# Reordering the steps of two pipelined normalisations in a two-block transformer kernel

## The edit

In `norms`, on VectorE and ScalarE, tiles 0 and 1 are handled in one loop, then tiles 2 and 3 together: both get their gain and post-norm variance before tile 2 is scaled. The second weight block of each seam (`late`) is worked in two halves, one after the squares of tile 2 or the scaling of tile 2, one after those of tile 3. ScalarE rounds tile 0 after the squares of the updated tile 1. GpSimd takes the roots in the matching order. The buffer `m_gained` is gone: the gain is made in place in `m_sb` and waits for the squares of these rows. The mask `tri` is made earlier on GpSimd. TensorE's transposes stand at other places among the products.

```diff
--- before.py
+++ after.py
@@ -139,8 +139,9 @@
 
 NORMS = [("pre0", t) for t in range(TT)]
 for _r in (1, 2):
-    for _t in range(TT):
+    for _t in (0, 1):
         NORMS += [(f"post{_r}", _t), (f"pre{_r}", _t)]
+    NORMS += [(f"{_n}{_r}", _t) for _n in ("post", "pre") for _t in (2, 3)]
 NORMS += [("ln", t) for t in range(TT)] + [("c", t) for t in range(TT)] + [("final", t) for t in range(TT)]
 NCOL = {n: i for i, n in enumerate(NORMS)}
 
@@ -219,7 +220,6 @@
         oT_hi, oT_lo = act_hi[:, 0:KD, :], act_lo[:, 0:KD, :]
 
         m_sb = view(0, TT, D)
-        m_gained = view(9216, TT, D)
         xn = view(4096, 2, D)
         junk = view(6144, D)
         sg = view(7168, 2, S)
@@ -457,12 +457,12 @@
 
                 nc.gpsimd.memset(biases[0:CHUNK, h % 4, BIAS_W - CHUNK:BIAS_W], NEG).then_inc(bias_ready, 1)
             reciprocal_roots("post1", "pre1")
-            reciprocal_roots("post2", "pre2")
-            pool.wait_ge(x_updated, 2 * TT)
+            pool.wait_ge(pv_done, U_FOX)
             nc.gpsimd.memset(tri, 1.0).then_inc(tri_made, 1)
             pool.wait_ge(tri_made, 1)
             nc.gpsimd.affine_select(out=tri[:, 0:P], in_=tri[:, 0:P], compare_op=ALU.is_ge, fill=0.0, base=0,
                                     pattern=[[1, P]], channel_multiplier=-1).then_inc(tri_made, 1)
+            reciprocal_roots("post2", "pre2")
             reciprocal_roots("ln")
             reciprocal_roots("c")
             pool.wait_ge(aconst_loaded, 32)
@@ -518,22 +518,20 @@
                     act.wait_ge(x_updated, TT * (r - 1) + t + 1)
                     sum_squares(name, t, x_sb[:, t, :])
 
-                squares_b(0)
-                squares_x(0)
-                squares_b(1)
+                for t in (0, 1):
+                    squares_b(t)
+                    squares_x(t)
                 round_xT(name, 0)
-                squares_x(1)
                 split(early)
+                round_xT(name, 1)
                 squares_b(2)
-                round_xT(name, 1)
-                split(late)
+                squares_b(3)
                 squares_x(2)
-                squares_b(3)
-                if r == 1:
-                    squares_x(3)
+                parts = split_parts(late)
+                step(parts, 2)
+                squares_x(3)
+                step(parts, 2)
                 round_xT(name, 2)
-                if r == 2:
-                    squares_x(3)
                 round_xT(name, 3)
 
             def attention(lo, hi, o_done):
@@ -938,39 +936,39 @@
                     nc.vector.tensor_tensor(xT_lo[part], xp[q % 4][:, :].rearrange("p (c s) -> p c s", s=P), xT_hi[part].bitcast(F32),
                                             ALU.subtract).then_inc(xT_split, 1)
 
-            def norms(r, src, add_b, gain_b, early, late):
+            def norms(r, add_b, gain_b, early, late):
 
                 post, pre = f"post{r}", f"pre{r}"
 
+                def gained_tile(t):
+                    add_b(t)
+                    gain_b(t)
+                    variance(post, t, D)
+
                 def update(t):
-                    variance(post, t, D)
-                    scale_rows(x_sb[:, t, :], src[:, t, :], post, t, x_sb[:, t, :], ALU.add).then_inc(x_updated, 1)
-
-                def scale(t):
+                    scale_rows(x_sb[:, t, :], m_sb[:, t, :], post, t, x_sb[:, t, :], ALU.add).then_inc(x_updated, 1)
+
+                for t in (0, 1):
+                    gained_tile(t)
+                    update(t)
                     variance(pre, t, D)
+                    if t == 1:
+                        split_xT(pre, 0)
                     scale_x(pre, t)
-
-                add_b(0)
-                gain_b(0)
-                update(0)
-                scale(0)
-                add_b(1)
-                gain_b(1)
-                update(1)
-                split_xT(pre, 0)
-                scale(1)
                 split(early)
-                add_b(2)
-                gain_b(2)
                 split_xT(pre, 1)
+                gained_tile(2)
                 update(2)
-                add_b(3)
-                gain_b(3)
-                split(late)
-                scale(2)
+                gained_tile(3)
+                variance(pre, 2, D)
                 update(3)
+                scale_x(pre, 2)
+                parts = split_parts(late)
+                step(parts, 2)
+                variance(pre, 3, D)
+                scale_x(pre, 3)
+                step(parts, 2)
                 split_xT(pre, 2)
-                scale(3)
                 split_xT(pre, 3)
 
             def attention(lo, hi, o_done):
@@ -1090,7 +1088,7 @@
                 begin_variance("post1", t)
                 gain_wo(0, t)
             split(FIRST["wo0"] + 3)
-            norms(1, m_sb, lambda t: None, lambda t: gain_wo(1, t), FIRST["wo1"] + 2, FIRST["wo1"] + 3)
+            norms(1, lambda t: None, lambda t: gain_wo(1, t), FIRST["wo1"] + 2, FIRST["wo1"] + 3)
 
 
             def add_down(h, t):
@@ -1103,9 +1101,9 @@
 
             def gain_down(h, t):
                 dve.wait_ge(gpost_loaded, 32)
-                dve.wait_ge(*freed(USE[f"down1{h}"] + t))
+                dve.wait_ge(sumsq_done, SCOL["post2" + "ab"[h], t] + 1)
                 part = slice(W * h, W * h + W)
-                nc.vector.tensor_tensor(m_gained[:, t, part], m_sb[:, t, part], g_post[:, part], ALU.mult).then_inc(gained, 1)
+                nc.vector.tensor_tensor(m_sb[:, t, part], m_sb[:, t, part], g_post[:, part], ALU.mult).then_inc(gained, 1)
                 dve.wait_ge(gained, TT * h + t + 1)
 
             def gated_chunk(f, i, turn=0):
@@ -1139,11 +1137,11 @@
                             if t < TT:
                                 add_down(0, t)
                             if t:
+                                begin_variance("post2", t - 1)
                                 gain_down(0, t - 1)
-                                begin_variance("post2", t - 1)
                         split(b + 4)
 
-            norms(2, m_gained, lambda t: add_down(1, t), lambda t: gain_down(1, t), FIRST["down11"] + 3, FIRST["down11"] + 4)
+            norms(2, lambda t: add_down(1, t), lambda t: gain_down(1, t), FIRST["down11"] + 3, FIRST["down11"] + 4)
 
 
             for t in range(TT):
@@ -1553,15 +1551,10 @@
                     step(mha, 1)
 
             token_major(FIRST["wo0"], USE["wo0"], (4, 4), W, oT_hi, oT_lo, heads_ready, last_heads)
-            token_major(FIRST["wo1"], USE["wo1"], (4, 4), W, oT_hi, oT_lo, after=transposes_at("pre1", {(0, 2, 3): 0, (1, 2, 2): 1}),
+            token_major(FIRST["wo1"], USE["wo1"], (4, 4), W, oT_hi, oT_lo, after=transposes_at("pre1", {(0, 2, 3): 0, (1, 2, 1): 1}),
                         order=((0, 0), (1, 0), (0, 1), (1, 1), (0, 2), (0, 3), (1, 2), (1, 3)))
 
 
-            def last_transposes():
-                transpose_tile("pre1", 3)
-                yield
-
-            third_tile = last_transposes()
             for half in range(2):
                 tok = slice(S // 2 * half, S // 2 * half + S // 2)
                 for i in range(2):
@@ -1576,10 +1569,10 @@
                         tiles_ready("pre1", TT)
                     for c in range(2):
                         if half == 0:
+                            if i == c == 1:
+                                transpose_tile("pre1", 3)
                             open_bank(e + c)
-                        last_tile = half == 0 and i == c == 1
-                        feature_chunk(b, e + c, c, KD, xT_hi, xT_lo, tok, full=half == 1, steps=third_tile if last_tile else None,
-                                      at=(4,) if last_tile else ())
+                        feature_chunk(b, e + c, c, KD, xT_hi, xT_lo, tok, full=half == 1)
             for f in range(2):
                 with pe.Fori(0, GU_LOOP[f][1]) as turn:
                     for i in range(GU_LOOP[f][0], GU_LOOP[f][0] + 2):
@@ -1593,12 +1586,12 @@
                 for h in range(1 if f else 2):
                     token_major(FIRST[f"down{f}{h}"], USE[f"down{f}{h}"], (4, 4, 3), W, act_hi, act_lo, gated_ready)
             token_major(FIRST["down11"], USE["down11"], (4, 4, 3), W, act_hi, act_lo,
-                        after=transposes_at("pre2", {(1, 2, 2): 0, (2, 3, 0): 1}),
+                        after=transposes_at("pre2", {(1, 2, 3): 0, (2, 2, 2): 1}),
                         order=((0, 0), (0, 1), (0, 2), (0, 3), (1, 0), (2, 0), (1, 1), (2, 1), (1, 2), (1, 3), (2, 2), (2, 3)))
 
 
             token_major(FIRST["a_v"], USE["a_v"], (4, 4), W, xT_hi, xT_lo, lambda i, t: tiles_ready("pre2", t + 1) if i == 0 else None,
-                        transposes_at("pre2", {(1, 1, 0): 2, (0, 2, 2): 3}), ((0, 0), (0, 1), (1, 0), (1, 1), (0, 2), (1, 2), (0, 3), (1, 3)))
+                        transposes_at("pre2", {(1, 0, 1): 2, (1, 1, 3): 3}), ((0, 0), (0, 1), (1, 0), (1, 1), (0, 2), (1, 2), (0, 3), (1, 3)))
```

## What the kernel has to compute

```python
def first_block(x, ...):
    h = rms_norm(x, g_pre_mix)
    m = chunk_relpos_attention(h, w_qkv, w_o, rel_bias)      # ends in a product with w_o
    x = x + rms_norm(m, g_post_mix)                          # post1
    h = rms_norm(x, g_pre_ffn)                               # pre1
    x = x + rms_norm(swiglu(h, w_gate, w_up, w_down), g_post_ffn)   # post2
    return x

def second_block(x, ...):
    h = rms_norm_2(x, norm_g)                                # pre2
    proj = h @ w_in                                          # its first columns: a_v
    ...                                                      # four mixing branches, gates
    return rms_norm_2(x + merged @ w_out, final_g)

def rms_norm(x, g):
    return x * rsqrt(mean(x * x, axis=-1) + 1e-6) * g
```

## The kernel as it stood

| what | value |
|---|---|
| median of 3 runs | 1350.02 us (1349.86 to 1350.12) |
| the profiled execution | 1349.86 us, span 1348.1 us |
| mean granted TensorE clock | 0.997 |
| TensorE matmul busy | 1313.8 us (97%) |
| VectorE busy | 696.8 us (52%) |
| ScalarE busy | 554.4 us (41%) |
| GpSimd busy | 31.8 us (2%) |
| chain that ended last | PE 90%, DVE 5%, issue 2%, ACT 2%, DMA 1% |

### Profiler output for the unedited kernel

The page is one execution under the profiler, slowest core; times in us unless marked ns, Lnnn a source line. Parts: engine busy times, 40 slices in busy tenths (PEclk is TensorE's granted clock), DMA queues, the critical chain, the costliest instruction groups (busy, mean ns, idle before and its releaser), DMA issues.

```text
span 1348.1 us, 17159 instructions
## 1 busy us (share of the span) xinstructions
PE 1313.8 (97%) x6320; PEld 1090.1 (81%) x6320; DVE 696.8 (52%) x1371; ACT 554.4 (41%) x1155; POOL 31.8 (2%) x67
## 2 busy tenths in 40 slices
PE   6999999989999999999999999999999999999997
PEld 5888887888888888888788788777877778888886
DVE  5278887553333233335774568664545433443444
ACT  5367776443223222223553323554335442322322
POOL 3000000000000000000110000000000000000000
PEclk9999999999999999999999999999999999999999
DMA  6212212114222322222243233112322022232241
GB/s 232 98 67 79 75 44 83 63 63 156 93 94 94 125 94 93 94 94 94 98 167 127 68 138 107 34 61 94 99 90 94 32 94 94 94 110 94 98 153 62
DMA packets 22306, 129.53 MB, mean 96 GB/s; under 512 B 2644, under 2 KB 4820, under 8 KB 8408
## 3 DMA queue, kind: packets, MB, share of 16 engines
q1 hardware_dynamic: 19928, 126.44, 26.9%
q10 hardware_dynamic: 2304, 2.10, 0.5%
HBM read 124.33 MB, written 4.20 MB: 95 GB/s over the span
## 4 chain that ended last, share of the span: by engine, by line
PE 90%; DVE 5%; issue 2%; ACT 2%; DMA 1%; POOL 0%; SPq 0%; DVEq 0%; POOLq 0%; ACTq 0%
PE bank L1400 27%; PE bank L1402 27%; PE bank L1401 27%; PE ob L1512 4%; PE sc L1492 2%; PE tp L1501 2%; DVE w_lo L895 1%; DMA x_sb<-in_x 1%; DVE arena L924 1%; POOL rstd L447 0%; DVE xT_lo L938 0%; DVE negmax L1009 0%; ACT arena L503 0%; DVE x_sb L924 0%; ACT arena L565 0%
## 5 line engine op out<-in xcount | busy, mean ns | idle before, releaser
L1400 PE MATMUL bank<-xT_hi,w_hi 128*128 128x512 f32 (+1 forms) x1144 | 452.0, 395 | 4.6 <-DVE w_lo L895 3.9
L1402 PE MATMUL bank<-xT_hi,w_lo 128*128 128x512 f32 (+1 forms) x1144 | 440.0, 385 | 0.0
L1401 PE MATMUL bank<-xT_lo,w_hi 128*128 128x512 f32 (+1 forms) x1144 | 439.5, 384 | 0.0
L895 DVE TENSOR_TENSOR w_lo<-w_raw,w_hi 128x512 fp32r<-128x512 f32 x428 | 272.1, 686 | 271.8 <-ACT w_hi L489 270.9
L489 ACT ACTIVATE w_hi<-w_raw 128x512 fp32r<-128x512 f32 x428 | 239.1, 620 | 136.6 <-PE bank L1402 136.3
L1400 PEld LDWEIGHTS bank<-xT_hi,w_hi 128*128 128x128 f32 x1144 | 216.1, 189 | 47.3 <-DVE w_lo L895 5.6
L1402 PEld LDWEIGHTS bank<-xT_hi,w_lo 128*128 128x128 f32 x1144 | 215.6, 188 | 43.1
L1401 PEld LDWEIGHTS bank<-xT_lo,w_hi 128*128 128x128 f32 x1144 | 216.2, 189 | 40.0 <-issue 1.2
L497 ACT ACTIVATE arena<-bank 128x512 f32<-128x512 f32 x90 | 53.6, 597 | 210.1 <-PE bank L1402 209.8
L1400 PE MATMUL bank<-w_hi,act_hi 128*128 128x512 f32 x304 | 120.1, 395 | 0.0
L1402 PE MATMUL bank<-w_hi,act_lo 128*128 128x512 f32 x304 | 118.4, 390 | 0.0
(11 more groups left out here) (158 smaller groups left out, 1346.6 us busy)
## 6 DMA issues: line engine op xcount, KB each, us to landing
w_raw<-in_weights SPq DMA_DIRECT2D x107, 1024.0 KB, 4.8
x_sb<-in_x SPq DMA_DIRECT2D x4, 512.0 KB, 7.4
arena<-in_bias ACTq DMA_DIRECT2D x16, 128.0 KB, 2.4
x_dram<-x_sb SPq DMA_DIRECT2D x1, 2048.0 KB, 11.2
x_sb<-x_dram SPq DMA_DIRECT2D x1, 2048.0 KB, 11.1
out<-arena SPq DMA_DIRECT2D x4, 512.0 KB, 2.6
arena<-cum_dram SPq DMA_DIRECT2D x1, 1024.0 KB, 4.7
g_first<-in_g_first SPq DMA_DIRECT2D x1, 512.0 KB, 5.2
```

The costliest lines, as they stand in the source:

```text
L895: nc.vector.tensor_tensor(w_lo[b % RING][:, cols], w_raw[b % RING][:, cols], w_hi[b % RING][:, cols].bitcast(F32), ALU.subtract).then_inc( ...
L1400: nc.tensor.matmul(ps, hi_l, hi_r, start=first, stop=False)
L1401: nc.tensor.matmul(ps, hi_l, lo_r, start=False, stop=False)
L1402: return nc.tensor.matmul(ps, lo_l, hi_r, start=False, stop=last)
```

## A guess before measuring

TensorE bounds the kernel (97% busy). First seam 0 to +1 us; second seam waits of 2.9, 5.9 and 1.1 us less 3 to 4 us, put at +6 us, plus 1.4 us half clock: about +7 us, 1357 us, range 1351.5 to 1361.5.

## Measured

New time over old: 1.006, so slower.

The changed kernel takes 1358.36 us (median of 4 runs, 1357.04 to 1358.88), the kernel before 1349.94 us in the same job. The ratio is 1.006, with a 95% interval of 1.0043 to 1.0079: slower by about 8 us.

What follows compares the result with a forecast made beforehand.

Steps and rivals of the forecast that it cites:

- Tile 1 late at the second seam: Second seam: tile 1 ready at about 645.2 us instead of scaled at 642.75 us, about 2.9 us of TensorE wait.
- The second weight block behind both updates and the scaling of tile 2: Second seam, VectorE: the block's first quarter comes at 659.5 us, TensorE wants it at 653.6 us: 5.9 us.
- The last half of that block: Second seam: the second weight block's last half, split behind tile 3, costs 1.1 us more.
- The half clock after the long wait: Second seam: TensorE's half clock after so long an idle stretch adds about 1.4 us.
- The first seam: After the attention output product: TensorE's wait changes cause, from tile 2 to weight quarters, and keeps its length: 0 to +1 us.
- Present waits that would go: Second seam: some 3 to 4 us of TensorE's present waits go, taken off the added waits.
- The strongest other side: First seam: weight quarters fit into gaps counted as busy; the 3.44 us wait and its half clock go, 1344.5 us; faster 0.12.

## Review

### Why the prediction was right, and where its terms were off

The prediction said slower by about 7 us, with 1357 us; measured were 1358.36 us, a ratio of 1.006 (1.0043 to 1.0079).

The main cause: at the second normalisation seam the steps on VectorE and ScalarE are now in an order that gives TensorE its next operands too late. From the first add of that seam to the first product after `a_v` the kernel takes 51.92 us in place of 43.84 us. With this seam alone put back the stretch is 43.84 us again, and the ratio to the kernel before is 1.0006 (0.9996 to 1.0015). The larger part is the order: with the second buffer kept the new order costs 6.17 us on this stretch; the gain in place, which waits for the squares of its rows, costs 3.91 us under the old order; both together 8.08 us. Undone one after the other, the 8.08 us come back as 1.91 us (second buffer), 2.53 us (second weight block ahead of tile 3, with the transposes' places), 1.10 us (tile 0 rounded and split before tile 1's squares and variance) and 2.54 us (the remainder, mainly tile 2 ahead of tile 3 again). The sizes depend on the order of undoing, since each step hides part of another, and each stretch is that of one execution with the clock it happened to get: TensorE's idle time alone falls by 1.66, 1.60, 0.85 and 2.07 us. What each stretch grew by lies within the interval of that run's ratio, but the ratios do not tell neighbouring steps apart.

Point by point:

- Tile 1 late at the second seam: forecast 2.9 us of wait, 2.58 us measured. VectorE scaled it at 643.5 to 644.8 us; the forecast was an end at 645.2 us. The sum over the rows in program order was right in kind and 0.4 us long.
- The second weight block behind both updates and the scaling of tile 2: forecast first quarter at 659.5 us and 5.9 us of wait; TensorE went on at 658.84 us after 5.37 us. This was the largest term, and it held. The block alone was not the whole story, though: with it moved ahead of tile 3, 2.52 us came back, because a wait of 2.47 us for the scaled tile 2 came behind it.
- The last half of that block, said to cost 1.1 us more: this missed, it cost nothing. VectorE began it at 661.41 us, so that its first quarter was there at about 662.1 us, and TensorE, at half clock, asked for it at 663.12 us only. At full clock it would have asked at about 661.05 us, an estimate from six matmuls of 0.227 us and 0.85 us of transposes behind 658.84 us, and waited about 1 us. So this term and the half clock overlap, and the forecast added them.
- The half clock after the long wait: mis-sized, about 1.4 us forecast and about 2.7 us measured (5.59 us for nine matmuls and eight transposes that take about 2.9 us). The first seam's figure was carried over, where the half clock fell on shorter matmuls (256 columns in place of 512) after a shorter wait (3.44 us in place of 5.37 us).
- Present waits that would go, put at 3 to 4 us: mis-sized. The waits for tile 1's split (0.43 us), for the block (1.05 us) and for tile 2 (0.23 us) went, 1.71 us by these rows. The 0.69 us for the block after `a_v` stayed in both kernels, and all of TensorE's idle time in the stretch before was 2.93 us, so that 3 to 4 us of idle time were not there to go.
- The first seam, 0 to +1 us by a wait that changes its cause and keeps its length: the cause was right. TensorE waited for the last quarter of the weight block until 285.60 us (285.9 us forecast), 3.05 us in place of 3.44 us for tile 2. A wait of 1.25 us for tile 1, which the forecast did not name, came in as well, and one of 0.50 us behind the seam went. The sign was not right: the stretch from the first gain to the second seam was 0.20 us shorter in the profiled runs. Over many runs this seam's share stays open, between -0.5 and +2 us.
- The strongest other side, that the quarters fit into gaps of VectorE and the 3.44 us wait goes for 1344.5 us: the first wait did go, but a wait for weights of nearly the same length took its place, and the second seam lost 8 us. The terms named for it, 3.44 us and 1.4 us, give 1345.2 us.

The errors partly cancel: 0.9 us too much in the two waits, 1.1 us for a wait that did not come, 1.3 us too little for the clock, 1.3 us or more too much for waits that went. The forecast's own terms come to 7.3 to 9.3 us, of which about 7 us was taken. So the way and the main wait were foreseen, and that the sum came within 1.4 us of the measured time is partly luck. The terms as read here add up to 8.9 us at the second seam, 0.9 us more than the stretch grew: at the three waits that went, the matmuls on either side start 0.82, 1.43 and 0.61 us apart in place of 0.227 us, 2.2 us in all rather than 1.71 us, and the rest is not assigned.

### What to carry to other kernels

Where several engines in program order feed a saturated one, write down for each operand when the saturated engine asks for it and serve the operands in that order; treating tiles in pairs, or a weight block in two halves between tiles, delays the first to be asked for. An in-place step that saves a buffer also makes its chain wait for every reader of the old values (0.86 us for each tile of the changed kernel). A step moved alone shows only part of its worth, as the next late operand waits behind it: undo the steps cumulatively and read the same stretch of each trace.

### What the runs showed of the hardware that was not expected

Equal waits of TensorE are followed by half clock in some executions and not in others. At the first seam seven profiled kernels have the same steps, and TensorE waits between 2.95 and 3.06 us for the weight block. Two of them, in windows of 2 us behind it: first the changed kernel with only the second buffer put back (wait 2.96 us), then the one with the second buffer, the weight block ahead of tile 3 and the early rounding of tile 0 (wait 2.97 us):

```profile
286.00:288.00 2.00, 2.00 (x11) 2.00 (x11) 0.80 (x2) 0.00 (x0) 0.00 (x0) 0.50 0.60 115
288.00:290.00 2.00, 2.00 (x11) 2.00 (x11) 0.00 (x0) 0.00 (x0) 0.00 (x0) 0.50 0.97 410
290.00:292.00 2.00, 2.00 (x14) 2.00 (x12) 0.00 (x0) 0.13 (x1) 0.00 (x0) 0.62 0.00 0
```

```profile
286.00:288.00 2.00, 2.00 (x19) 2.00 (x18) 0.69 (x2) 0.00 (x0) 0.00 (x0) 1.00 0.55 135
288.00:290.00 2.00, 2.00 (x20) 2.00 (x19) 0.21 (x1) 0.84 (x2) 0.00 (x0) 1.00 0.92 389
290.00:292.00 2.00, 2.00 (x19) 2.00 (x18) 1.08 (x2) 1.53 (x2) 0.00 (x0) 1.00 0.00 0
```

The granted clock (the column after POOL) is 0.50 of 2.4 GHz, which is 1.2 GHz, for over 4 us in the first and 1.00 throughout in the second. From the first gain to the second seam the three profiled kernels without the drop take 369.9 to 370.0 us, the four with it 371.4 to 372.5 us. So up to 2.6 us of a single execution hang on whether the clock drops behind that wait. The second seam shows the same: a wait of 2.58 us in the changed kernel left the clock at 1.00, and one of 2.59 us, with the weight block moved ahead of tile 3, was followed by 0.50. The stretch of a seam, read in the trace, told the steps apart where the times of these runs, spread over 1.5 to 3.4 us, hardly did, but it carries such a drop where one falls into it. The page "TensorE: Matmul & The Clock Gate" of the Trainium skill says in its section "What's actually happening" that the gate's observation runs freely and does not start with the kernel; the seven traces agree with it, with 0 to over 4 us at half clock after the same 3 us wait, but do not show that this is the cause.
